# A decoder trunk's weight blocks shared by pairs of tiles in layer 1, with the expert dots and sums laid over other stretches

## The chip, the cores and the metric

The kernel runs on one core of a Trainium2 chip. The metric is the device time of one execution in microseconds; of the kernel before there are three runs and one profiled execution.

## What is computed

Two decoder layers over 512 tokens of width 1024, float32, and a final RMSNorm. Each layer has a token mixer (6 heads of forgetting attention, 4 of latent attention, 6 of stick-breaking attention, side by side) and then a PEER channel mixer, which picks experts for each token and fetches their rows from memory:

```python
for l in range(2):
    h = rms_norm(x, attn_norm_g[l]);  x = x + hybrid_mixer(h, w_in[l], ..., w_out[l])
    h = rms_norm(x, ffn_norm_g[l]);   x = x + peer_ffn(h, w_query[l], keys1[l], keys2[l], u[l], v[l])
out = rms_norm(x, final_norm_g)

def peer_ffn(h, ...):                       # 8 heads, 128 keys per half, 16 picks per head
    q = (h @ w_query).reshape(t, 8, 256)
    s1, s2 = q[..., :128] @ keys1.T, q[..., 128:] @ keys2.T
    # top 16 of each half, 256 sums, top 16 of them: 128 expert ids and gates per token
    act = einsum('cd,chkd->chk', x, u[ids])             # the "dots"
    a = gelu(act) * gates
    return einsum('chk,chkd->cd', a, v[ids])            # the "sums"
```

u and v have 16384 rows of 1024 floats in each layer. All attention is causal, so token tile i of 128 sees i + 1 blocks of keys.

## The kernel before

The work is cut into eight steps n: tiles 0 to 3 (128 tokens each) through layer 0, then the same four through layer 1 (n = 4 to 7). Each engine has its own program, written out by hand, and they meet at semaphores.

**A step's own chain.** SP loads 16 weight blocks (`BLOCKS`: seven of w_in, three of w_out, six of w_query; 1024 x 384 or 1024 x 256) into a ring of two slots, `w_ring`; a slot is loaded again when TensorE has finished the block before it. `mixer` multiplies the normed tile by the seven input blocks and makes the latent projections. `attention` goes through 16 heads; for head i, TensorE forms the scores, VectorE masks and reduces (`first`, and `second` for the stick-breaking heads), ScalarE takes exponentials, TensorE turns the result and multiplies it by v. `output` norms y (labels y, z), multiplies by three output blocks (wo) and norms again (ffn). `routing` multiplies by six query blocks, forms the key scores in two halves g, and VectorE picks the top 16 of 128 keys and of 256 sums for each half (`best16`), which gives 64 expert ids a half.

**The expert rows.** While step n runs, the experts of step n - 1 are worked off. GpSimd issues one indirect DMA for each of a tile's 128 picks: 128 tokens x 1024 floats, once from u and once from v. The destination is a ring of R = 16 buffers; G = 4 make a group, a tile has 32 groups of u and 32 of v. GpSimd's order is fixed: all u of tile m, all v of tile m, all u of tile m + 1. It waits for a free buffer, that is for a dot (u) or a sum (v) four groups back. VectorE takes the dot of each u row with the normed tile, which lies in PSUM as `acc` (L1230); ScalarE takes the Gelu (`weigh`), VectorE multiplies by the gates (`weights`), TensorE turns the coefficients (coT), ScalarE spreads them, and TensorE sums the v rows into `acc` (L678); `add_experts` adds it to x.

**Where in a step.** `POINTS` names 32 places in a step, and `rows(n, label)` in VectorE's and TensorE's programs works off at each place the groups that a table gives it:

```python
U_POINTS = POINTS.index("head3") + 1
V_FIRST = POINTS.index("head7")
U_AT = [[g for g in range(GROUPS) if g * U_POINTS // GROUPS == i] if i < U_POINTS else [] for i in range(len(POINTS))]
V_AT = [[] if i < V_FIRST else [g for g in range(GROUPS) if g * (len(POINTS) - V_FIRST) // GROUPS == i - V_FIRST]
        for i in range(len(POINTS))]
```

So VectorE takes a tile's 32 groups of dots over ten places, from "norm" to "head3" of the next step, and TensorE the 32 groups of sums over the places from "head7" to "last" of the same step. After step 7 only tile 7's dots and sums are left, and the final norm.

Of the kernel before, what the change touches and what calls it, by code (L numbers as in the profile page):

```python
# [71 lines left out]
def FIRST(n):  # L72

    return isinstance(n, int) and n == 0


def BLOCKS_SEEN(n):


    return n % TILES + 1  # L80


R = 16
G = 4
# [11 lines left out]
POINTS = (["norm", "fk", "fv", "cc", "sk", "sv", "cum", "kvup"]  # L96
          + [f"head{i}" for i in HEAD_POINTS] + ["y", "z", "wo", "ffn"]
          + ["g0a", "g0b", "g0c", "g0d", "g1a", "g1b", "g1c", "g1d", "last"])
assert len(POINTS) == 32, len(POINTS)


U_POINTS = POINTS.index("head3") + 1
V_FIRST = POINTS.index("head7")
U_AT = [[g for g in range(GROUPS) if g * U_POINTS // GROUPS == i] if i < U_POINTS else [] for i in range(len(POINTS))]
V_AT = [[] if i < V_FIRST else [g for g in range(GROUPS) if g * (len(POINTS) - V_FIRST) // GROUPS == i - V_FIRST]
        for i in range(len(POINTS))]
assert sum(U_AT, []) == sum(V_AT, []) == list(range(GROUPS))
# [22 lines left out]
class Places:  # L130
# [5 lines left out]
    def next(self, label):  # L136
        assert POINTS[self.i % len(POINTS)] == label, (POINTS[self.i % len(POINTS)], label)
        self.i += 1
        return (self.i - 1) % len(POINTS)


class Ring:
# [3 lines left out]
    def __init__(self, bufs, fills):  # L146
        self.bufs = bufs
        self.labels = [x for x, _ in fills]
        self.by = [e for _, e in fills]
        self.per = {e: self.by.count(e) for e in "av"}  # L150

    def slot(self, label):
        return self.labels.index(label) % self.bufs

    def full(self, n, label):
        return n * len(self.labels) + self.labels.index(label) + 1

    def done(self, n, label):

        i = self.labels.index(label)  # L160
        return n * self.per[self.by[i]] + self.by[:i].count(self.by[i]) + 1

    def before(self, n, label):

        i = self.labels.index(label) - self.bufs
        return None if i < 0 else (self.by[i], self.done(n, self.labels[i]))


PA = Ring(2, [("fq", "a"), ("fk", "a"), ("fv", "a"), ("cc", "v"), ("kf", "v"), ("sq", "a"), ("sk", "a"),
              ("sv", "a"), ("cum", "v"), ("qup", "v"), ("kvup", "a")]  # L170
# [1179 lines left out]
```

## Time and profile before

| | |
|---|---|
| three runs | 3293.49 us median, 3287.59 to 3297.42 |
| the profiled execution: its time, its span | 3292.73 us, 3290.7 us |
| busy: PE, DVE, ACT, POOL | 1866.4, 2002.5, 354.8, 1968.1 us |
| moved by DMA | 1273.85 MB, 387 GB/s over the span |
| TensorE's granted clock, mean | 0.741 of full speed |

Times are microseconds from the span's start. PE is TensorE, DVE VectorE, ACT ScalarE, POOL GpSimd. L1230 is line 1230 of the kernel. A row of the timeline is start, duration, engine, line, operation, out<-in, shapes, count, and in brackets the engine's idle time before it with what ended it; a matmul of float32 shows as two records. A row of a table by stretches is start:end, length, the busy time and the instructions of PE, PEld, DVE, ACT and POOL, the granted clock of TensorE (1.00 is full speed), the busy share of the 16 DMA engines, and GB/s.

### The profile page before, as it was taken

The page shows a single profiled execution, that of the slowest core. Times are in us where ns is not written, and L with a number is a line of the kernel's source. Part 1 is how long each engine was busy: PE and PEld are TensorE (multiplying, and loading weights), DVE is VectorE, ACT ScalarE, POOL GpSimd, SP SyncE. Part 2 cuts the span into 40 slices and gives each one's busy share as a digit, 9 for nine tenths or more (in the row PEclk, how much of TensorE's full clock was granted, in tenths as well). Part 3 has the DMA queues.
Part 4 walks back from the last instruction along what each step waited for, and adds up shares of the span by engine and source line. Part 5 has one row for each costly group of instructions (what it writes and reads, how often), then busy time and mean ns, then how long its engine had stood idle before and what let it go on. Part 6 is the DMA issues. An engine that isn't in the chain of part 4 may idle for free.

```text
span 3290.7 us, 30622 instructions
## 1 busy us (share of the span) xinstructions
PE 1866.4 (57%) x10529; PEld 1084.7 (33%) x10529; DVE 2002.5 (61%) x4889; ACT 354.8 (11%) x906; POOL 1968.1 (60%) x2096
## 2 busy tenths in 40 slices
PE   7733478537775387741686247853677538760054
PEld 5632225323344144431253222532334324430011
DVE  1397824887268861878329782488726886289800
ACT  1200110002100031000110011000210003100000
POOL 1035675666656566556756567466666656657775
PEclk9766589765897679775798658976589767885567
DMA  6369999999999999999999999999999999999998
GB/s 224 116 237 413 410 404 405 412 412 377 411 405 412 412 382 412 410 414 410 409 393 412 412 409 396 395 412 412 378 408 403 412 412 383 403 402 391 410 410 346
DMA packets 318074, 1273.85 MB, mean 387 GB/s; under 512 B 35809, under 2 KB 37601, under 8 KB 301537
## 3 DMA queue, kind: packets, MB, share of 16 engines
q0 software_dynamic: 294912, 1073.87, 82.3%
q1 hardware_dynamic: 23008, 198.03, 14.8%
q8 instruction: 85, 1.39, 0.2%
q14 instruction: 69, 0.56, 0.0%
HBM read 1269.66 MB, written 2.10 MB: 386 GB/s over the span
## 4 chain that ended last, share of the span: by engine, by line
DVE 33%; DMA 26%; PE 17%; POOL 14%; issue 6%; ACT 2%; DVEq 0%; POOLq 0%; ACTq 0%
DMA ring<-in_u_dram,stage_u 17%; DVE ring L1230 16%; POOL ring L438 9%; DMA ring<-in_v_dram,stage_v 6%; POOL ring L419 6%; PE acc L678 5%; PE pa L473 4%; PE pa L484 3%; DMA w_ring<-in_w_blocks_dram 2%; PE pb L460 2%; DVE top_i L1151 2%; DVE scr L1155 2%; DVE pos L1151 2%; DVE top L1148 2%; DVE scr L1189 1%
## 5 line engine op out<-in xcount | busy, mean ns | idle before, releaser
L438 POOL DMA_INDIRECT ring<-in_v_dram,stage_v x1024 | 984.3, 961 | 560.2 <-issue 282.8
L1230 DVE CUSTOM_DVE_ANT_0 ring<-ring,acc 128x1024 f32<-128x1024 f32 x1024 | 1208.4, 1219 | 181.7 <-DMA ring<-in_u_dram,stage_u 144.9
L419 POOL DMA_INDIRECT ring<-in_u_dram,stage_u x1024 | 965.1, 943 | 566.1 <-DVE dots L1230 296.5
L678 PE MATMUL acc<-ring,spread 128*32 128x512 f32 x4096 | 626.2, 746 | 314.8 <-DMA ring<-in_v_dram,stage_v 314.6
L473 PE MATMUL pa<-hT,w_ring 128*128 128x128 f32 x3584 | 448.1, 289 | 209.8 <-DVE scr L992 195.5
L473 PEld LDWEIGHTS pa<-hT,w_ring 128*128 128x128 f32 x3584 | 436.9, 204 | 244.8 <-issue 222.1
L678 PEld LDWEIGHTS acc<-ring,spread 128*32 128x32 f32 x4096 | 140.0, 125 | 698.0 <-issue 694.1
L484 PE MATMUL pa<-w_ring,hT 128*128 128x384 f32 (+1 forms) x768 | 284.7, 535 | 109.9 <-DMA w_ring<-in_w_blocks_dram 56.8
L484 PEld LDWEIGHTS pa<-w_ring,hT 128*128 128x128 f32 x768 | 166.2, 221 | 226.8 <-issue 91.0
L1148 DVE MAX8 top<-scr 128x8 f32<-128x128 f32 x256 | 52.7, 279 | 241.2 <-ACTq L862 240.6
L460 PE MATMUL pb<-consts,scr 128*128 128x128 f32 (+1 forms) x408 | 103.0, 375 | 87.8 <-DVEq L1043 81.1
L460 PE MATMUL pb<-consts,c_cur 128*6 128x128 f32 x8 | 2.9, 364 | 238.6 <-DVE c_cur L1016 238.6
L558 PE MATMUL pa<-kT_fox,qT_fox 64*128 64x128 f32 (+3 forms) x96 | 68.2, 812 | 107.3 <-DVE nmax L1058 100.6
L460 PEld LDWEIGHTS pb<-consts,scr 128*128 128x128 f32 (+1 forms) x408 | 62.9, 182 | 197.9 <-DVEq L1043 92.4
L1131 DVE TENSOR_TENSOR x_all<-x_all,pa 128x384 f32<-128x384 f32 (+1 forms) x24 | 12.2, 510 | 178.2 <-PE pa L484 178.2
L1235 DVE TENSOR_TENSOR x_all<-x_all,acc 128x1024 f32<-128x1024 f32 x8 | 9.7, 1215 | 160.3 <-PE acc L678 160.3
L411 POOL COPY stage_u<-ids 128x64 uint32<-128x64 uint32 x16 | 3.9, 245 | 172.0 <-DVE ids L1201 171.9
L1065 DVE SCALAR_TENSOR_TENSOR scr<-scr 128x128 f32<-128x128 f32 (+3 forms) x48 | 23.7, 493 | 132.2 <-PE pb L460 129.4
L707 PE MATMUL pb<-consts,gel 128*128 128x128 f32 x1 | 0.5, 475 | 163.5 <-DVE gel L1221 163.5
L809 ACT COPY scr<-pb 128x128 f32<-128x128 f32 (+3 forms) x128 | 53.9, 421 | 338.2 <-PE pb L460 338.2
L1230 DVE DVE_READ_ACCUMULATOR2_ANT dots<- 128x1 f32 x1024 | 84.7, 83 | 0.0
L460 PEld LDWEIGHTS pb<-consts,c_cur 128*6 128x6 f32 x8 | 0.7, 84 | 239.3 <-DVE c_cur L1016 239.3
(151 smaller groups left out, 1779.6 us busy)
## 6 DMA issues: line engine op xcount, KB each, us to landing
w_ring<-in_w_blocks_dram SPq DMA_DIRECT2D x104, 1536.0 KB, 9.2
w_ring<-in_w_blocks_dram SPq DMA_DIRECT2D x24, 1024.0 KB, 8.5
ring<-in_u_dram,stage_u POOLq DMA_INDIRECT x1024, 15.1
ring<-in_v_dram,stage_v POOLq DMA_INDIRECT x1024, 11.2
x_all<-in_x_dram SPq DMA_DIRECT2D x4, 512.0 KB, 13.2
out_dram<-x_all SPq DMA_DIRECT2D x4, 512.0 KB, 6.6
w_kf<-in_w_in_kf_dram SPq DMA_DIRECT2D x8, 152.0 KB, 10.7
ffn_gain<-in_ffn_g_dram SPq DMA_DIRECT2D x2, 512.0 KB, 12.4
```

Of the source, the lines that this page charges most:

```text
L419: pool.indirect_dma_start(out=ring[:, u_slot(i, j), :], out_offset=None, in_=u_d, in_offset=bass.IndirectOffsetOnAxis(ap=stage_u[:, i * G ...
L438: pool.indirect_dma_start(out=ring[:, v_slot(i, j), :], out_offset=None, in_=v_d, in_offset=bass.IndirectOffsetOnAxis(ap=stage_v[:, i * G ...
L460: mm = nc.tensor.transpose(pb[0:rows, PB.slot(label), i * P:(i + 1) * P], s, ident)
L473: mm = nc.tensor.matmul(pa[:, PA.slot(label), j * P:(j + 1) * P], block_of(i)[:, c, j * P:(j + 1) * P], hT[:, c, :], start=(c == 0), stop= ...
L484: mm = nc.tensor.matmul(pa[:, PA.slot(label), 0:w], hT[:, c, :], block_of(i)[:, c, :], start=(c == 0), stop=(c == KC - 1))
L558: nc.tensor.matmul(o, qT_fox[r, i // 2, :], kT_fox[r, i // 2, 0:w], start=True, stop=False)
L678: mm = nc.tensor.matmul(acc[j * QUAD:(j + 1) * QUAD, c * 512:c * 512 + 512], spread[:, q % 2, j, first:first + QUAD], ring[:, v_slot(i, j) ...
L809: nc.scalar.copy(pt[:, i % 2, 0:w], pb[:, PB.slot(f"p{i}"), 0:w]).then_inc(pb_free["a"], 1)
L1148: ins = nc.vector.max(v[:, a:b], s)
L1151: ins = nc.vector.max_index(i[:, a:b], v[:, a:b], s)
L1155: ins = nc.vector.match_replace(out=s, in_to_replace=v[:, a:b], in_values=s, imm_value=GONE)
L1230: nc.vector.tensor_tensor_reduce(row, row, acc[:], 1.0, 0.0, ALU.mult, ALU.add, dots[:, i * G + j:i * G + j + 1]).then_inc(s_dot, 1)
```

## The change

The steps are grouped by `PLAN`. In layer 0 nothing is grouped; in layer 1 tiles 4 and 5 go through as one step, and 6 and 7 as another. Such a pair loads each weight block once, and TensorE uses it for both tiles before the slot is free. Within a pair the mixer, the output blocks and the query blocks alternate between the tiles, the attention of the first tile with its y norm comes ahead of the second's, and VectorE routes half 0 of both tiles and then half 1 of both.

`PHASES` says for each tile at which places, now counted over all steps, its dots run from and to, where its Gelu lies, and where its sums run from and to. Tiles 0 to 5 have an entry. Tiles 6 and 7 have none; they form `TAIL` and are worked off after the last step, one behind the other. (In `PHASES` the first number of a place is the index of the group of steps: 0 to 3 for the single tiles, 4 for the pair (4,5), 5 for the pair (6,7).)

Further: h_dot is gone, since the normed tile is formed again from x when its dots begin (`open_acc`, VectorE writes `acc` itself, ScalarE's copy is gone); h lies in the scratch tile `scr`; GpSimd's copies of the ids into stage_u and stage_v are gone and the ids are double-buffered; slices by register (`bass.ds`) are constants; the gain of the ffn norm is loaded by a semaphore of its own; semaphore counts come from lists instead of n times a constant.

```diff
+PLAN = [(0,), (1,), (2,), (3,), (4, 5), (6, 7)]
+WHERE = {n: (s, t) for s, ts in enumerate(PLAN) for t, n in enumerate(ts)}
...
+def places_of(ts):
+
+    return (["norm", "fk", "fv", "cc", "sk", "sv"]
+            + [f"{x}{t}" for t in range(len(ts)) for x in ("cum", "kvup")]
+            + [x for t in range(len(ts)) for x in [f"head{i}.{t}" for i in HEAD_POINTS] + [f"y{t}", f"z{t}"]]
+            + ["wo", "ffn"]
+            + [f"g{g}{x}{t}" for g in range(2) for t in range(len(ts)) for x in "abcd"] + ["last"])
...
+PHASES = {
+    0: ((1, "norm"), (1, "head14.0"), (1, "head15.0"), (1, "wo"), (2, "fv")),
+    1: ((2, "cc"), (2, "y0"), (2, "z0"), (2, "ffn"), (3, "cum0")),
+    2: ((3, "kvup0"), (3, "z0"), (3, "z0"), (3, "g0a0"), (4, "sv")),
+    3: ((4, "cum0"), (4, "head14.0"), (4, "head15.0"), (4, "head1.1"), (4, "last")),
+    4: ((5, "norm"), (5, "kvup1"), (5, "kvup1"), (5, "head5.0"), (5, "y0")),
+    5: ((5, "z0"), (5, "head14.1"), (5, "head15.1"), (5, "wo"), (5, "last")),
+}
+TAIL = [m for m in range(STEPS) if m not in PHASES]
...
+for m_, (u0_, u1_, w_, v0_, v1_) in PHASES.items():
+    for at_, a_, b_ in ((U_AT, u0_, u1_), (V_AT, v0_, v1_)):
+        a_, b_ = PLACES.index(a_), PLACES.index(b_) + 1
+        for g_ in range(GROUPS):
+            at_[PLACES[a_ + g_ * (b_ - a_) // GROUPS]].append((m_, g_))
+    WEIGH_AT[PLACES[PLACES.index(w_)]] = m_
+    GATE_AT[PLACES[PLACES.index(w_) + 1]] = m_
+    TURN_AT[PLACES[PLACES.index(w_) + 1]] = m_
+    ADD_AT[v1_] = m_
...
                     if i >= WSLOTS:
-                        sp.wait_ge(pa_full, PA.full(n, BLOCK_FILLS[i - WSLOTS]))
-                    elif not FIRST(n):
-                        sp.wait_ge(pa_full, PA.full(n - 1, BLOCK_FILLS[i - WSLOTS]))
+                        sp.wait_ge(pa_full, PA.full(ts[-1], BLOCK_FILLS[i - WSLOTS]))
+                    elif s:
+                        sp.wait_ge(pa_full, PA.full(last, BLOCK_FILLS[i - WSLOTS]))
...
                 if i % (GROUPS // 2) == 0:
-                    k = i // (GROUPS // 2)
-                    pool.wait_ge(s_ids, 2 * m + k + 1)
-                    pool.wait_ge(s_dot, m * PICKS + (k + 1) * HALF)
-                    nc.gpsimd.tensor_copy(stage_u[:, k * HALF:(k + 1) * HALF], ids[:, k * HALF:(k + 1) * HALF]
-                                          ).then_inc(s_stage_u, 1)
-                    pool.wait_ge(s_stage_u, 2 * m + k + 1)
+                    pool.wait_ge(s_ids, ROUTE_NO[m, i // (GROUPS // 2)])
...
+            def routing(ts):
...
+                def query(i):
+                    for n in ts:
+                        pe.wait_ge(pb_free["a"], PB.done(n, "gT1"))
+                        cols_T(n, 10 + i, f"wq{i}")
...
+                query(0)
+                rows("g0a0")
+                query(1)
+                rows("g0b0")
+                query(2)
+                for t in range(len(ts)):
+                    key_scores(t, 0)
+                query(3)
+                rows("g0c0")
+                query(4)
+                rows("g0d0")
+                query(5)
+                if len(ts) == 2:
+                    for x in "abcd":
+                        rows(f"g0{x}1")
+                rows("g1a0")
+                key_scores(0, 1)
+                for x in "bcd":
+                    rows(f"g1{x}0")
+                if len(ts) == 2:
+                    rows("g1a1")
+                    key_scores(1, 1)
+                    for x in "bcd":
+                        rows(f"g1{x}1")
...
+            for m in TAIL:
+                turn_coef(m)
+                for i in range(GROUPS):
+                    sum_rows(m, i)
...
+            def open_acc(m):
+
+                nc.vector.scalar_tensor_tensor(
+                    out=acc[:], in0=x_all[:, m % TILES, :], scalar=ffn_scale[:, m:m + 1], in1=ffn_gain[:],
+                    op0=ALU.mult, op1=ALU.mult).then_inc(s_hot, 1)
+                dve.wait_ge(s_hot, m + 1)
...
+            for s, ts in enumerate(PLAN):
+                mixer(ts)
+                for t, n in enumerate(ts):
+                    attention(t, n)
+                output(ts)
+                for g in range(2):
+                    for t, n in enumerate(ts):
+                        routing(t, n, g)
+                for t, n in enumerate(ts):
+                    hand_over(t, n)
+                after = PLAN[s + 1] if s + 1 < len(PLAN) else ()
+                for t, n in enumerate(after[:1]):
+                    norm_in(t, n)
+                    norm_out(t, n)
+                rows("last")
...
+            for m in TAIL:
+                for i in range(GROUPS):
+                    dot_rows(m, i)
+                weights(m)
+                if m == STEPS - 1:
+                    for t in range(TILES - 1):
+                        final_norm(t)
+                add_experts(m)
```

## Rows read from the trace of the kernel before

**Rows 1.** The page's head and its DMA part.

```profile
span 3290.7 us, 30622 instructions
...
DMA packets 318074, 1273.85 MB, mean 387 GB/s; under 512 B 35809, under 2 KB 37601, under 8 KB 301537
...
q0 software_dynamic: 294912, 1073.87, 82.3%
```

**Rows 2.** The page's DMA issues: queue, count, KB each, median us to landing.

```profile
w_ring<-in_w_blocks_dram SPq DMA_DIRECT2D x104, 1536.0 KB, 9.2
...
w_ring<-in_w_blocks_dram SPq DMA_DIRECT2D x24, 1024.0 KB, 8.5
...
w_kf<-in_w_in_kf_dram SPq DMA_DIRECT2D x8, 152.0 KB, 10.7
```

**Rows 3.** The table by stretches: step 0, step 1, step 7, the end.

```profile
0.00:216.00 216.00, 131.26 (x732) 107.48 (x732) 88.08 (x352) 35.20 (x109) 26.35 (x33) 0.79 0.49 184
...
216.00:603.00 387.00, 226.21 (x1292) 131.91 (x1292) 245.67 (x611) 40.51 (x111) 241.30 (x257) 0.75 0.99 396
...
2562.00:2954.00 392.00, 246.67 (x1388) 144.19 (x1388) 258.52 (x609) 50.42 (x111) 248.82 (x263) 0.76 1.01 404
...
2954.00:3283.00 329.00, 93.25 (x513) 19.70 (x513) 159.43 (x274) 7.88 (x17) 226.76 (x243) 0.61 0.99 395
```

**Rows 4.** The table by stretches: a seam, sums of step 1, dots of step 2.

```profile
401.00:413.00 12.00, 9.15 (x33) 6.75 (x37) 4.26 (x17) 7.68 (x22) 6.55 (x7) 0.50 1.03 410
...
413.00:599.00 186.00, 140.00 (x932) 70.52 (x924) 79.77 (x291) 20.96 (x55) 118.00 (x124) 0.89 1.02 405
...
606.00:791.00 185.00, 81.37 (x332) 54.98 (x332) 157.99 (x288) 10.26 (x30) 115.45 (x125) 0.64 1.02 412
```

**Rows 5.** VectorE's timeline, step 4: first of 12 dots, and what follows them.

```profile
1534.27 1.22 DVE L1230 CUSTOM_DVE_ANT_0 ring<-ring,acc 128x1024 f32<-128x1024 f32 x1 [2.30 <-ACT kT_mla L779]
...
1547.97 0.28 DVE L1058 CUSTOM_DVE_ANT_0 scr<-pa,consts 128x128 f32<-128x128 f32 x1
```

**Rows 6.** TensorE's timeline, step 0: output blocks, query blocks.

```profile
110.11 16.51 PE L484 MATMUL pa<-w_ring,hT 128*128 128x384 f32 x48 [0.78 <-DVE hT L1121]
...
133.40 16.86 PE L473 MATMUL pa<-hT,w_ring 128*128 128x128 f32 x128 [0.67 <-ACT hT L845]
```

**Rows 7.** TensorE's timeline, step 4: two sum groups, a projection block, one sum group.

```profile
1703.28 3.64 PE L678 MATMUL acc<-ring,spread 128*32 128x512 f32 x32
...
1721.55 5.62 PE L473 MATMUL pa<-hT,w_ring 128*128 128x128 f32 x48
...
1746.42 3.35 PE L678 MATMUL acc<-ring,spread 128*32 128x512 f32 x16 [5.01 <-DMA ring<-in_v_dram,stage_v]
```

**Rows 8.** VectorE's timeline, step 0: where its stages begin and end.

```profile
62.22 0.17 DVE L1016 COPY c_cur<-pa 128x6 f32<-128x6 f32 x1 [13.74 <-PE pa L519]
...
67.67 0.23 DVE L1044 COPY scr<-scr 128x128 f32<-128x128 f32 x1
...
70.98 0.29 DVE L1058 CUSTOM_DVE_ANT_0 scr<-pa,consts 128x128 f32<-128x128 f32 x1 [3.08 <-PE pa L559]
...
99.17 0.22 DVE L1097 RECIPROCAL rinv<-rsum 128x10 f32<-128x10 f32 x1 [0.43 <-ACT scr L802]
...
109.36 0.69 DVE L1121 TENSOR_TENSOR hT<-pb,gT_out 128x512 f32<-128x512 f32 x1 [0.16 <-PE pb L460]
...
126.66 0.42 DVE L1131 TENSOR_TENSOR x_all<-x_all,pa 128x256 f32<-128x256 f32 x1 [3.28 <-PE pa L484]
...
154.09 1.64 DVE L1148 MAX8 top<-scr 128x8 f32<-128x128 f32 x8 [23.09 <-ACTq L862]
...
212.94 0.20 DVE L1201 CAST ids<-ids_f 128x64 uint32<-128x64 f32 x1
```

**Rows 9.** VectorE's timeline, step 7: one stick-breaking head to the next.

```profile
2793.62 0.69 DVE L1080 TENSOR_TENSOR scr<-scr 128x512 f32<-128x512 f32 x1
...
2798.54 0.69 DVE L1080 TENSOR_TENSOR scr<-scr 128x512 f32<-128x512 f32 x1
```

More of the change, by code:

```diff
@@ L842, in routing, with output @@
-            def routing(n):
-                for j in range(2):
-                    take(n, PB, pb_full, f"gT{j}")
-                    nc.scalar.copy(hT[:, 4 * j:4 * j + 4, :].rearrange("p a n -> p (a n)"), pb[:, PB.slot(f"gT{j}"), :]
-                                   ).then_inc(pb_free["a"], 1)
+                rsqrt(NORM_NO[n, "y"], stat[:, t, 16:19], stat[:, t, 20:23])
+                places(f"y{t}")
+                places(f"z{t}")
+            def output(ts):
+                places("wo")
+                for t, n in enumerate(ts):
+                    act.wait_ge(pa_free["v"], PA.done(n, "wo2"))
+                    squares(x_all[:, n % TILES, :], stat[:, t, 0:1], junk).then_inc(s_ss, 1)
+                    act.wait_ge(s_ss, NORM_NO[n, "ffn"])
+                for t, n in enumerate(ts):
+                    rsqrt(NORM_NO[n, "ffn"], stat[:, t, 4:5], stat[:, t, 8:9])
@@ L848, in queries, with routing @@
+            def routing(ts):
+                for t, n in enumerate(ts):
+                    for j in range(2):
+                        take(n, PB, pb_full, f"gT{j}")
+                        nc.scalar.copy(hT[:, t, 4 * j:4 * j + 4, :].rearrange("p a n -> p (a n)"),
+                                       pb[:, PB.slot(n, f"gT{j}"), :]).then_inc(pb_free["a"], 1)
+                places("ffn")
                 def queries(i):
                     w = BLOCKS[10 + i][2]
-                    take(n, PA, pa_full, f"wq{i}")
@@ L901, in _ @@
             act.wait_ge(s_zero, 10 + DEPTH)
-            def step(n):
-                mixer(n)
-                attention(n)
-                output(n)
-                routing(n)
-                assert links[0] == ACT_LINKS, links
-                norm_squares(n + 1, (n + 1) % TILES)
-                links[0] = 0
-                rsqrt(n + 1, 1, stat[:, 4:5], stat[:, 8:9])
-                act.wait_ge(s_acc_free, n + 1)
-                act.wait_ge(s_h, 4 * n + 4)
-                nc.scalar.copy(acc[:], h_dot[:]).then_inc(s_hot, 1)
@@ L930, in _ @@
[L930 to L936 removed]
+            for t, n in enumerate(PLAN[0]):
+                norm_in(t, n)
+            act.wait_ge(s_load, NLOADS)
+            for s, ts in enumerate(PLAN):
+                mixer(ts)
+                for t, n in enumerate(ts):
+                    attention(t, n)
+                output(ts)
+                routing(ts)
+                for t, n in enumerate(PLAN[s + 1] if s + 1 < len(PLAN) else []):
+                    norm_in(t, n)
@@ L1256, in _ @@
             dve.sem_inc(s_dot, PICKS)
-            dve.sem_inc(s_acc_free, 1)
-            def step(n):
-                mixer(n)
-                attention(n)
-                output(n)
-                routing(n)
-                rows(n, "g1d")
-                rows(n, "last")
-                hand_over(n)
-                assert links[0] == DVE_LINKS, links
-                links[0] = 0
-                norm(n + 1)
-                if not FIRST(n):
-                    add_experts(n - 1)
-                crossed(n)
```

1080 lines of the change are left out of this document (561 added, 519 removed).

## The prediction

> **What bounds the kernel now.** I read the page's head and its queues first [rows 1]: 1273.85 MB in a span of 3290.7 us, 1073.87 MB of it in the queue that GpSimd feeds (the expert rows). The issues [rows 2] say how often: 128 weight blocks in eight steps, 16 a step. The step table comes next [rows 3]. Step 0 has no expert rows to fetch and moves 184 GB/s; step 1 lasts 387 us at 396 GB/s, step 7 392 us at 404, those between are like them, and the end, where only tile 7's rows are left, lasts 329 us. So after 216 us the transfers set the time, and the engines' chain fits under them. The third view cuts step 1 to 2 at its seams [rows 4]: 12 us between the last dot and the first sum (heads 4 to 6 and the Gelu), 186 us of sums, 185 us of dots, with the DMA share at 1.01 to 1.03 in all of them. A seam costs nothing because the ring holds 16 rows ahead.
>
> The units. A row group (4 rows of 128x1024 f32) is 2.10 MB: 5.12 us at 410 GB/s, 164 us for a tile's 32 groups, twice a tile. A step's weights are 1/8 of 188.7 MB and 0.156 MB for w_kf [rows 2]: 23.7 MB, 58 us, 3.7 us a block. On VectorE 12 dots fit between 1534.27 and 1547.97 [rows 5]: 1.142 us each, 146 us a tile, so the dots beat their transfers by only 18 us. A sum group takes 1.82 us of TensorE (two in 3.64) and a projection block 5.6 us for one tile [rows 7]; three output blocks together take 16.51 [rows 6].
>
> **What is removed.** Tiles 5 and 7 share tile 4's and 6's blocks: 2 x 23.7 MB less. At 410 GB/s that is 116 us, if nothing else changes. The u and v rows stay: 1073.7 MB. The stage copies of GpSimd, ScalarE's eight copies of h_dot into acc and the dynamic slices go too. They lie beside transfers that run at 1.01 or more, so I count them at 0 (bounds 0 and, at a microsecond a tile for a copy that would be waited for, -8 us). VectorE instead writes acc itself ahead of each tile's dots; that lies in the seams below, where the ring's 20 us cover it in steps 1 to 3 (1 us a tile if they don't).
>
> **What is moved.** Transfers can only fill time while somebody frees ring slots. GpSimd's list is still u then v of each tile in order, so a stretch in which neither dots nor sums advance holds its queue after 4 groups (20 us). I count the groups that PHASES puts into each step: step 1 57, step 2 58, step 3 64, the pair (4,5) 77, the pair (6,7) 128, after them 128. Transfers alone would need 350, 355, 386, 452, 713 and 655 us (58 us of weights in each step): 2911. With step 0's 216 and 8 at the end it is 3135. The kernel before by this count is 216 + 7 x 386 + 328 + 8 = 3252 against 3290.7 measured, some 5.5 us a step too low.
>
> SP's queue: a slot is now free only when the second tile has used its block (the wait on ts[-1]), and behind that wait stand all later blocks. A block then lasts TensorE 11 us for two tiles, and a load lands in 9.2 us at the median [rows 2], so in the pairs the other slot's use covers it: 0. Without that cover it would be up to 5 us a block.
>
> Now the chain of each step against its transfers.
>
> Steps 1 to 3. Dots now run on through the attention. VectorE's work among them is about 13 us in the mixer (5.7 from 62.22 to 67.67 [rows 8], an estimate of as much for the latent norm, 2 of waits) and, for heads of 256 to 512 columns, 20 to 25 us: a stick-breaking head of 512 columns is 4.9 us with its waits [rows 9], of which 3.9 are VectorE's. 146 + 35 is 181 us, under the 185 to 195 us that the rows and 9 blocks take. The seams grow: last dot, norm of y, three output blocks, for step 2 the ffn norm too: 30 to 36 us [rows 6, 8] against 20 of ring and 8 to 12 of weights. I add 10, 6 and 15 us: 360, 361, 401.
>
> The pair (4,5), stretch by stretch:
> a. Mixer, TensorE alone: 14 blocks of 5.5, hT and kf 9 (estimate), and 13 groups of sums 24: 110 us. Transfers need 94.
> b. Dots of tile 3 from cum0 to head14.0: 146, the two small up-projections and tile 4's heads (28 us for 16 of them alone, 70.98 to 99.17 [rows 8], about 11 of it VectorE's) 28: 174 us, VectorE full.
> c. Seam: head 15, Gelu, y's norm 10 us (99.17 to 109.36), two heads: 20 us.
> d. The first 13 groups of sums beside tile 5's heads and its y: heads of 256 columns need 35 us unloaded (estimate between the 28 of 128 columns and 4.9 a head at 512 [rows 8, 9]); with 1.8 us of sums on TensorE between them, and the norm, 69 us. 9 groups have to land in it: 46.
> e. Output blocks of two tiles 30 (16.51 for one, with a wait for a block in it), the ffn norms 11 (6.7 for one tile, 126.66 to 133.40 [rows 6, 8]), 2 groups: 43 us.
> f. Routing. TensorE needs 34 us for the first three query blocks of two tiles and the scores (16.86 us for one tile [rows 6]); then VectorE routes four half tiles in order, 29.4 us each (154.09 to 212.94 is two of them [rows 8]): 118. With the hand-over and the next norm 160 us. The 17 groups and 8 blocks in it need 117, and before its last query block TensorE passes only four places, one group each. Behind key_scores(1, 1) on TensorE stand the last four places of sums: it waits for ScalarE's copy of the scores before, and that for VectorE's third half tile; GpSimd waits behind the sums.
> Sum 576 us for 452 us of transfers: 124 us in which the queue is held. In the kernel before the same 59 us of routing per tile lie under 186 us of sums, so they cost nothing; here two tiles' routing lies behind one tile's sums.
>
> The pair (6,7) has two tiles of rows. Dots of tile 4 with the mixer: 178 (VectorE 146 + 32; transfers 170). Seam 21. Sums of tile 4 in the attention: 145, by transfers. y's norm with add_experts and acc 12 (here sums end and dots begin around it). Dots of tile 5 beside 512-column heads: 172. Seam with both output projections: 51. Sums of tile 5 from "wo" on: 92 us until the last query block, then 18 groups: 182 (VectorE's routing is through by 174). Sum 761, 48 over its transfers.
>
> After the last step two tiles are left where one was: 655 us by [rows 3] (one takes 329 us, its end included).
>
> **Sum.** 216 + 360 + 361 + 401 + 576 + 761 + 655 + 8 = 3338 us. Against the profiled execution's span of 3290.7 it is 47 more. Its own time, 3292.7, stands 0.8 below the median 3293.5, so the metric is forecast at 3340; the spans below are within 2 us of it. Put otherwise: 116 us of transfers are saved, and some 165 us of new held queue are bought.
>
> What no row shows: two tiles' instructions in one step, and how much of a tile's chain hides beside the other's. Lower bound for the pair (4,5): transfers alone, 452 us (every stretch covered). Upper bound: nothing hidden, a to f with neither dots nor sums 386 us, 146 of dots, and 77 groups x 1.82 of sums: 672 us. I take 576, since a, b and f (444 us of it) are each one engine's busy time from rows, where nothing is left to hide. For the pair (6,7) the same gives 713 to 800.
>
> The Trainium skill (Perfetto Trace Analysis, Identifying the Most-Contended Engine) says that the gain comes from unloading the engine that is most contended. By that the time is that of rival 1. The trace agrees on which one it is: 1.01 to 1.03 of the DMA engines in [rows 4]; in step 0, at 0.49 [rows 3], the same rule names none.
>
> **Rivals.**
> 1. The transfers stay the bound everywhere: 3135 + 39 (the 5.5 us a step that my count misses) = 3174 us. For it: seven steps in a row ran so [rows 3]. Against it: step 0's chain, and b and f above. 0.08.
> 2. The pairs hide more than I grant. Place: e and f of the pair (4,5), and the second seam of (6,7). TensorE's queries of one tile run beside the other's norm, sums advance there, and GpSimd is held only 60 us in the first pair and 20 in the second: 3338 - 64 - 28 = 3246. It decides (faster by 0.3%) when the two pairs together stay under 1280 us; my sum has 1337. 0.22, on the faster side.
> 3. It is as I worked it out: 3338, own range 3300 to 3375. 0.50.
> 4. TensorE slower in the pairs. The granted clock is 0.50 (1.2 GHz) in the 12 us after a stretch in which TensorE waited for VectorE's dots [rows 4], and a lone group of sums behind a wait for its rows took 3.35 us instead of 1.82 [rows 7]. With sums spread one by one over 32 places, and hT and output blocks starting cold, c to f grow by 40 to 60 us: 3390. 0.15.
> 5. Half of rival 2's hiding: 3292, no difference. 0.05.
>
> **From the cases to the numbers.** 0.3% (10 us) is about what this kernel's measurement can tell from no change. Slower: 0.47 of 3, all of 4: 0.62. Same: 0.03 of 3, 0.05 of 5 and 0.02 of 2: 0.10. Faster: 0.20 of 2 and 0.08 of 1: 0.28. The range reaches from rival 2's lower end to rival 4: 3235 to 3390.
>
> **What the profile after would show.** 1226 MB, 96 blocks. Steps 1 to 3 near 360, 361 and 401 us at 400 GB/s or more. If I am right, the pair (4,5) stands out: about 576 us at some 320 GB/s (185 MB), dots of tile 3 back to back (DVE full), GpSimd waiting on sums in the routing, then 655 us at 410 GB/s from the last step on. Wrong: a first pair under 520 us, or steps 1 and 2 over 380 us each (the seams are dearer than I think).

## The result, and the profile after

The median is 3444.39 us (3442.13 to 3447.69, four runs), against 3290.64 us for the kernel before, run beside it: a ratio of 1.0465, 95% interval 1.0445 to 1.0486, so 154 us slower. The forecast was 3340, range 3235 to 3390: the sign holds, the time lies outside.

First the page's head and its DMA part after, to be read against [rows 1, 2].

```profile
span 3445.6 us, 30500 instructions
...
DMA packets 313176, 1226.34 MB, mean 356 GB/s; under 512 B 35264, under 2 KB 36800, under 8 KB 300736
...
q0 software_dynamic: 294912, 1073.87, 79.3%
...
w_ring<-in_w_blocks_dram SPq DMA_DIRECT2D x78, 1536.0 KB, 9.1
...
w_ring<-in_w_blocks_dram SPq DMA_DIRECT2D x18, 1024.0 KB, 5.5
...
ring<-in_u_dram,ids POOLq DMA_INDIRECT x1024, 9.8
```

The blocks are 96 instead of 128 and the megabytes 47.5 less, as the diff says. Yet 1226 MB now take 155 us longer. Next, the waits of GpSimd after, the engine that issues the rows (line waited for and its releaser; us in total, times, longest).

```profile
POOL ring L500 <- PE acc L752: 430.5, 83, 45.7
...
POOL ring L486 <- DVE dots L1354: 232.1, 94, 43.1
...
POOL ring L486 <- PE acc L752: 33.9, 9, 16.1
POOL ring L500 <- DVE dots L1354: 28.3, 13, 8.2
```

That is 725 us of waiting for the sums (L752) or the dots (L1354) to free a slot. In the kernel before, the same four waits have 271.5, 296.5, 2.4 and 1.5 us, 572 together. The difference, 153 us, is within 2 us the slowdown.

Where does it lie? The table by stretches, after: step 0, steps 1, 2, 3, the pair (4,5), the pair (6,7), the end (columns as in [rows 3]).

```profile
0.00:217.00 217.00, 131.32 (x731) 107.75 (x731) 88.39 (x356) 34.73 (x107) 26.23 (x32) 0.78 0.49 183
217.00:575.00 358.00, 212.49 (x1147) 134.71 (x1147) 242.29 (x608) 40.07 (x110) 205.18 (x216) 0.71 0.93 372
575.00:970.00 395.00, 243.95 (x1276) 144.46 (x1276) 248.10 (x609) 44.90 (x110) 230.18 (x241) 0.70 0.96 379
970.00:1385.00 415.00, 261.67 (x1352) 158.23 (x1352) 254.59 (x612) 50.15 (x111) 234.22 (x247) 0.70 0.95 370
1385.00:1972.00 587.00, 362.95 (x2275) 229.85 (x2267) 328.79 (x961) 71.13 (x212) 306.11 (x323) 0.76 0.87 337
1972.00:2777.00 805.00, 501.84 (x2728) 291.00 (x2728) 503.42 (x1217) 92.57 (x216) 484.56 (x509) 0.72 0.90 354
2777.00:3445.00 668.00, 179.92 (x1027) 39.25 (x1027) 322.61 (x546) 13.85 (x32) 470.62 (x500) 0.64 1.00 400
```

Step 4 begins at about 1385 us in both kernels. Both, cut there; first before, then after:

```profile
0.00:1385.00 1385.00, 845.97 (x4752) 523.31 (x4752) 843.91 (x2177) 172.03 (x441) 758.33 (x810) 0.76 0.93 367
1385.00:3290.00 1905.00, 1020.42 (x5777) 561.37 (x5777) 1158.57 (x2713) 182.72 (x465) 1209.73 (x1287) 0.73 1.01 402
```

```profile
0.00:1385.00 1385.00, 849.42 (x4502) 545.15 (x4506) 833.37 (x2183) 169.84 (x438) 695.80 (x734) 0.72 0.88 344
1385.00:3445.00 2060.00, 1044.72 (x6030) 560.09 (x6022) 1154.82 (x2722) 177.56 (x460) 1261.29 (x1331) 0.71 0.92 364
```

Up to 1385 us the kernel after has moved 344 x 1385 = 476 MB, the one before 508: 32 MB behind, 78 us at 410 GB/s, and no weight has been shared yet. From there it has 16 MB less to move (47 saved, 32 owed). At 410 GB/s its 750 MB would take 1829 us; it needs 2060, so 231 us are lost, where the kernel before loses 1905 - 1868 = 37. Sum: 78 owed, 194 more lost, 116 saved: +156. So two parts of like size, 78 us each by this cut: the layout of dots and sums in steps 1 to 3, and what comes from step 4 on, pairs and their own seams together.

The single steps at their seams and dots. After: seam of step 1 (cut in three), dots of tile 1, seam, dots of tile 2, seam. Compare [rows 4].

```profile
410.00:420.00 10.00, 4.20 (x17) 3.53 (x17) 6.50 (x14) 5.23 (x9) 4.29 (x4) 0.50 0.96 365
420.00:430.00 10.00, 4.17 (x12) 2.87 (x13) 3.69 (x12) 2.67 (x11) 0.00 (x0) 0.50 0.02 9
430.00:445.00 15.00, 14.84 (x50) 9.05 (x52) 1.24 (x3) 0.00 (x0) 0.00 (x0) 0.90 0.41 135
642.00:825.00 183.00, 91.60 (x311) 60.80 (x309) 173.88 (x327) 27.15 (x67) 119.69 (x124) 0.55 1.01 394
825.00:859.00 34.00, 20.04 (x65) 13.18 (x65) 10.08 (x28) 7.55 (x19) 3.74 (x4) 0.75 0.62 226
1071.00:1259.00 188.00, 92.72 (x260) 57.02 (x259) 179.32 (x320) 30.03 (x62) 116.47 (x123) 0.51 0.94 352
1259.00:1289.00 30.00, 20.96 (x85) 16.47 (x85) 4.65 (x12) 6.10 (x12) 4.74 (x6) 0.72 0.68 265
```

After the last dot GpSimd issues one more group (x4), the DMA engines stay full for about 10 us, and then they move 9 GB/s. Idle time is length times (1 - GB/s / 410): 21, 15 and 11 us in the seams (the first by its whole, 35 us at 165 GB/s), 11, 7 and 27 us in the dots of tiles 0, 1, 2 (that of tile 0 lasts 193 us at 386). With 11 us in the sums that is 103 us in steps 1 to 3.

In the dots of tiles 1 and 2 VectorE is busy 174 of 183 and 179 of 188 us: it sets the pace. Rows then lie landed in the ring and wait for their dot, so fewer are under way. The median time from issue to landing in these two stretches after (642 to 825, 1071 to 1259), and in step 2's dots before (606 to 791), shows it:

```profile
ring<-in_u_dram,ids POOLq DMA_INDIRECT x112, 10.9
```

```profile
ring<-in_u_dram,ids POOLq DMA_INDIRECT x112, 6.5
```

```profile
ring<-in_u_dram,stage_u POOLq DMA_INDIRECT x113, 15.1
```

The transfers need less time than VectorE there, since few weight blocks are left to load. SP's timeline in the window of tile 1's dots after (642 to 825), and in that of step 2 before (606 to 791, as in [rows 4]):

```profile
646.12 17.10 SPq L447 DMA_DIRECT2D w_ring<-in_w_blocks_dram  x3
```

```profile
613.38 80.81 SPq L375 DMA_DIRECT2D w_ring<-in_w_blocks_dram  x7
```

Three blocks against seven; in the dots of tile 2 after there is one, issued at 1258.68, when the last dot is done.

### The profile page after: what moved, and what is told of

Its sections match the earlier page's. It is cut to its first block, busy times and chain, and to the rows that moved or that the text cites. A ratio compares the mean times of both kernels' runs of the same rounds, so it can differ in the third digit from the quotient of the medians.

```text
span 3445.6 us, 30500 instructions
## 1 busy us (share of the span) xinstructions
PE 1894.1 (55%) x10528; PEld 1105.2 (32%) x10528; DVE 1988.2 (58%) x4904; ACT 347.4 (10%) x897; POOL 1957.1 (57%) x2064
## 4 chain that ended last, share of the span: by engine, by line
DVE 34%; PE 23%; DMA 19%; POOL 14%; issue 7%; ACT 2%; DVEq 0%; POOLq 0%; ACTq 0%
DVE ring L1354 22%; DMA ring<-in_v_dram,ids_T 13%; POOL ring L500 10%; PE pa L535 7%; DMA ring<-in_u_dram,ids 6%; PE acc L752 6%; PE pa L546 5%; POOL ring L486 4%; PE pb L522 2%; DVE top_i L1273 1%; DVE scr L1199 1%; DVE scr L1277 1%; PE pa L629 1%; PE pa L628 1%; DVE pos L1273 1%
## 5 line engine op out<-in xcount | busy, mean ns | idle before, releaser
L500 POOL DMA_INDIRECT ring<-in_v_dram,ids_T x1024 | 977.6, 955 | 743.7 <-PE acc L752 430.5
L486 POOL DMA_INDIRECT ring<-in_u_dram,ids x1024 | 968.6, 946 | 720.2 <-issue 281.0
L1354 DVE CUSTOM_DVE_ANT_0 ring<-ring,acc 128x1024 f32<-128x1024 f32 x1024 | 1191.8, 1216 | 56.1 <-DMA ring<-in_u_dram,ids 31.4
L752 PE MATMUL acc<-ring,spread 128*32 128x512 f32 x4096 | 635.6, 755 | 405.6 <-DMA ring<-in_v_dram,ids_T 405.5
L535 PE MATMUL pa<-hT,w_ring 128*128 128x128 f32 x3584 | 435.3, 285 | 17.6 <-DMA w_ring<-in_w_blocks_dram 6.1
L752 PEld LDWEIGHTS acc<-ring,spread 128*32 128x32 f32 x4096 | 140.6, 127 | 825.0 <-issue 817.1
L522 PE MATMUL pb<-consts,scr 128*128 128x128 f32 (+1 forms) x600 | 154.7, 400 | 448.9 <-ACT scr L898 288.1
L522 PEld LDWEIGHTS pb<-consts,scr 128*128 128x128 f32 (+1 forms) x600 | 102.0, 198 | 562.5 <-ACT scr L898 313.4
L546 PE MATMUL pa<-w_ring,hT 128*128 128x384 f32 (+1 forms) x768 | 261.6, 502 | 36.4 <-DVE scr L1111 16.4
L628 PE MATMUL pa<-kT_fox,qT 64*128 64x128 f32 (+3 forms) x96 | 65.6, 783 | 59.2 <-DVE nmax L1179 54.1
L636 PE MATMUL pa<-kT_sb,qT 64*128 64x128 f32 (+3 forms) x96 | 62.7, 750 | 44.6 <-DVE nmax L1179 24.7
L1354 DVE DVE_READ_ACCUMULATOR2_ANT dots<- 128x1 f32 x1024 | 83.5, 82 | 0.0
L1179 DVE CUSTOM_DVE_ANT_0 scr<-pa,consts 128x128 f32<-128x128 f32 (+3 forms) x80 | 37.2, 487 | 69.0 <-PE pa L629 41.1
```

The source lines that it names most:

```text
L486: pool.indirect_dma_start(out=ring[:, u_slot(i, j), :], out_offset=None, in_=u_d, in_offset=bass.IndirectOffsetOnAxis(ap=ids[:, m % 2, i * ...
L500: pool.indirect_dma_start(out=ring[:, v_slot(i, j), :], out_offset=None, in_=v_d, in_offset=bass.IndirectOffsetOnAxis(ap=ids_T[:, m % 2, i ...
L522: mm = nc.tensor.transpose(pb[0:rows, PB.slot(n, label), i * P:(i + 1) * P], s, ident)
L535: mm = nc.tensor.matmul(pa[:, PA.slot(n, label), j * P:(j + 1) * P], block_of(i)[:, c, j * P:(j + 1) * P], hT[:, WHERE[n][1], c, :], start ...
L546: mm = nc.tensor.matmul(pa[:, PA.slot(n, label), 0:w], hT[:, WHERE[n][1], c, :], block_of(i)[:, c, :], start=(c == 0), stop=(c == KC - 1))
L628: nc.tensor.matmul(o, qT_fox[t][r, i // 2, :], kT_fox[r, i // 2, 0:w], start=True, stop=False)
```

## The experiments

All times are medians; the ratios are against the kernel before, which gave 3294.13, 3292.15, 3293.18 and 3294.17 us beside the four groups of runs. The expectations stand as written before each run. The tables of places are shortened: `m` stands for every tile.

**single_near: the new code without pairs, tiles laid as close as before.**

```
-PLAN = [(0,), (1,), (2,), (3,), (4, 5), (6, 7)]
+PLAN = [(0,), (1,), (2,), (3,), (4,), (5,), (6,), (7,)]
-PHASES = ...
+PHASES: m: ((m+1,"norm"), (m+1,"head3.0"), (m+1,"head3.0"), (m+1,"head7.0"), (m+1,"last")), m = 0..6
```

> The changed kernel's code with no pairs (PLAN of eight single steps) and each tile's dots and sums over the places of the kernel before: dots from norm to head3, Gelu, sums from head7 to last of the same step. Theory A (the loss lies in the pair steps' own chain and in the wide seams between a tile's dots and sums; the rewritten code costs nothing): 3290 us, within 10. Theory B (the rewrite itself costs: VectorE writes acc, h shares the scratch tile, one more wait in each norm): 10 us or more in each step, 3360 or more.

3288.20 us, ratio 0.999 (0.9978 to 1.0002), as expected. The rewritten parts (`open_acc`, ids without stages, constant slices) together cost nothing. This kernel is the base of the others.

**single_far: the same, with the wide layout in every step.**

```
+PHASES: m: ((m+1,"cc"), (m+1,"y0"), (m+1,"z0"), (m+1,"ffn"), (m+2,"fv"))
```

Here and in all single_mid kernels tile 0 begins at "norm" and tile 6 ends at "last".

> No pairs, but every tile's dots and sums over stretches like those of the changed kernel's tile 1: dots from cc to y, Gelu after y, sums from the ffn norm to the fv block of the next step. Theory A: the seam of some 34 us, in which nothing frees ring slots, and dots that run among the attention's work cost 10 to 20 us in each of seven steps: 3340 to 3420. Rival (the ring's 16 rows and the weight blocks cover a seam of that length): 3290 to 3310, and then the pairs alone carry the loss.

3457.17 us, 1.0503 (1.0485 to 1.052): 169 us more than single_near, with no pair at all, and 37 above the end of what I expected. By the stretches, step 1 and its seam (last dot to first sum) in single_far, then the same in single_near:

```profile
217.00:628.00 411.00, 253.36 (x1388) 153.84 (x1392) 243.14 (x612) 41.77 (x113) 234.95 (x248) 0.71 0.94 375
415.00:448.00 33.00, 20.70 (x69) 13.53 (x73) 8.48 (x24) 7.84 (x20) 3.68 (x4) 0.76 0.57 221
```

```profile
217.00:604.00 387.00, 224.37 (x1293) 131.57 (x1294) 246.70 (x611) 40.04 (x110) 241.18 (x254) 0.76 0.99 395
400.00:413.00 13.00, 8.38 (x29) 6.46 (x29) 5.63 (x18) 7.34 (x20) 7.49 (x8) 0.50 1.03 409
```

A seam of up to 13 us is covered (409 GB/s); one of 30 to 35 us is not, and step 1 grows by 24 us. At 410 GB/s its seam loses 15 us; its dots (198 us at 379 GB/s) and sums (180 us at 397) lose 15 and 6, where single_near loses 11 and 3 (183 us at 386, 191 us at 404). So the seam is about two thirds of it.

**seam5_near: only the second seam of the pair (6,7) made short.**

```
-    5: ((5, "z0"), (5, "head14.1"), (5, "head15.1"), (5, "wo"), (5, "last")),
+    5: ((5, "z0"), (5, "head7.1"), (5, "head7.1"), (5, "head10.1"), (5, "last")),
```

> The changed kernel with tile 5's entry alone changed: its dots end at head 7 of tile 7 instead of head 14, Gelu there, its sums begin at head 10 instead of after the output blocks. Theory A: the second seam of the pair (6,7), 50 us at 131 GB/s in the profile, shrinks to some 20 us: 3444 - 25 to 35 = 3409 to 3419. Rival (the pair is bound by its own chain and not by who frees the ring): no change, 3444.

3454.27 us, 1.0497 (1.0475 to 1.0519): 10 us more than the kernel after, where I expected 3409 to 3419. The stretches of seam5_near, the seam and the sums behind it:

```profile
2518.00:2532.00 14.00, 11.93 (x35) 6.96 (x39) 8.15 (x17) 9.48 (x18) 7.78 (x8) 0.50 1.03 408
2532.00:2761.00 229.00, 185.18 (x1295) 113.59 (x1287) 122.90 (x463) 29.55 (x62) 116.31 (x121) 0.90 0.84 316
```

The seam is 14 us and covered, where the kernel after has 50 us at 131 GB/s. But the sums then take 229 us at 316 GB/s, where the kernel after has 191 us at 366, and the pair ends no earlier. Behind its last sum TensorE waits until VectorE, still routing, takes the ids of tile 6 (L1368):

```profile
2786.53 0.47 PE L740 MATMUL yp<-consts,ids_f 128*128 128x128 f32 x1 [25.22 <-DVEq L1368]
```

So the pair's own chain (heads, output blocks, two tiles' routing) decides; the idle time has only moved.

**pairs_near: the pairs kept, the layout close everywhere.** PLAN as in the change; PHASES 0 to 2 as in single_near, 4 as in the change, 5 as in seam5_near, and

```
+    3: ((4, "norm"), (4, "kvup1"), (4, "kvup1"), (4, "head5.0"), (4, "last")),
```

> The changed kernel's pairs, with every seam short: tiles 0 to 2 as in the kernel before, tile 3 with dots from norm to the second up-projection and sums from head 5 on, tile 5 as in seam5_near. Theory A: steps 1 to 3 391 us each, the pair (4,5) some 490 (its chain with 64 groups instead of 77), the pair (6,7) 780, the end 668: 3320 to 3345, so the pairs still lose 1 to 2%. Rival (the wide seams are the whole loss and the pairs' saved 116 us then show): under 3240.

3382.35 us, 1.028 (1.0261 to 1.0299), 37 above the end of what I expected. The close layout wins back 62 us of the 154; the pairs alone cost 94 against single_near. Its stretches: pair (4,5), pair (6,7), end.

```profile
1386.00:1896.00 510.00, 325.68 (x2022) 221.53 (x2022) 332.06 (x961) 71.17 (x212) 247.79 (x262) 0.79 0.83 324
1896.00:2713.00 817.00, 489.36 (x2728) 280.84 (x2728) 506.99 (x1216) 92.41 (x216) 486.31 (x512) 0.73 0.90 354
2713.00:3380.00 667.00, 187.32 (x1027) 39.79 (x1027) 323.43 (x545) 13.86 (x32) 466.20 (x496) 0.62 0.99 394
```

At 410 GB/s the two pairs would need 403 and 705 us: 107 and 112 us lost in them, 219 together, for 116 saved.

The trace shows where 59 of the 219 us lie: in a seam of the other kind, from the last sum of tile 3 to the first dot of tile 4, while VectorE is still routing the pair. GpSimd's wait there, in pairs_near and then in the kernel after, and the stretch in pairs_near:

```profile
1913.78 0.94 POOL L486 DMA_INDIRECT ring<-in_u_dram,ids  x1 [63.42 <-DVE dots L1354]
```

```profile
1989.87 0.94 POOL L486 DMA_INDIRECT ring<-in_u_dram,ids  x1 [43.12 <-DVE dots L1354]
```

```profile
1857.00:1919.00 62.00, 16.70 (x112) 16.04 (x113) 55.39 (x177) 4.11 (x11) 4.00 (x5) 0.57 0.05 18
```

For 62 us the DMA engines move 18 GB/s while VectorE is busy 55 us. In single_near no wait for dots from 1385 us to the end of step 7 is longer than 7.8 us.

**after_thin and single_thin: what a byte of weights costs.** In layer 1 only the first quarter of each block is fetched, in the kernel after and in single_near; TensorE works as before, on stale data.

```
+                    part = KC * w // 4 if layer == 1 else KC * w
-                    sp.dma_start(w_ring[:, i % WSLOTS, 0:KC * w], ...
+                    sp.dma_start(w_ring[:, i % WSLOTS, 0:part], ...
```

> The changed kernel, but in layer 1 only the first quarter of each weight block is fetched (the rest of a slot keeps what was there, so the products of layer 1 are others): 35 MB less, all of it in the two pair steps, 86 us at 410 GB/s; the compute instructions are the same. Theory A (the pair steps are bound by the engines' own chain): 0 to 25 us less than the changed kernel, 3420 to 3445. Rival (the pair steps are bound by their transfers, only at a worse rate): 70 us or more less, under 3375.

> single_near with the same thinning of layer 1's blocks (again other products in layer 1): 71 MB less over four single steps, 173 us at 410 GB/s. Theory A (single steps with the near places are bound by transfers, with a chain not far under them): 100 to 173 us less, 3115 to 3190. Rival (no step is bound by transfers alone): under 50 us less, over 3240.

after_thin 3424.39 us, 1.0398 (1.0374 to 1.0423): 20 us for 35 MB, 86 us of transfers. single_thin 3186.38 us, 0.9673 (0.9649 to 0.9696): 102 us for 71 MB, 173 us of transfers. Both are as expected. A saved byte returns a quarter of its time in the pairs and over half in single steps.

**after_short: the dots made cheap.** The dots of tiles 3, 4 and 5 run over 128 of the 1024 columns; their rows are fetched whole.

```
+                    cols = 128 if m in (3, 4, 5) else D
-                    row = ring[:, u_slot(i, j), :]
+                    row = ring[:, u_slot(i, j), 0:cols]
```

> The changed kernel, but each dot of tiles 3, 4 and 5 (those taken inside the pair steps) goes over 128 of the 1024 columns, so those activations are others; the rows are still fetched whole. It takes some 0.85 us from each of 384 dots, 325 us of VectorE's time in the pair steps. Theory A: in the stretches with dots the rows' own landing is right behind (5.1 us a group against 4.6 us of dots), so only the attention's work among the dots is saved: 30 to 90 us less, 3355 to 3415. Rival (VectorE's time alone makes the pair steps): 200 us or more less, under 3245.

3400.57 us, 1.0326 (1.0312 to 1.0341): 44 us less than the kernel after, as expected. VectorE's pace in the pairs' dots is part of the price.

**after_route and single_route: the routing made short.** In layer 1 the first stage takes the best 8 and not 16, some 49 us less on VectorE in four tiles.

```
-                for a, b in ((0, 8), (8, 16)):
+                for a, b in ((0, 8),) if short else ((0, 8), (8, 16)):
```

> The changed kernel, but in layer 1 the top 16 of 128 keys are found only to the first 8 (the second half of each list keeps older values, so other experts are picked): no match_replace, no second max and index there. Of VectorE's routing 6.1 us go from each half tile (157.99 to 164.10 in the timeline), 24 us from each pair step, all in the stretch in which VectorE works alone: 49 us. Theory A (a pair step is bound by its own chain, and its routing is on it): 40 to 49 us less, 3395 to 3405. Rival (something else holds a pair step, such as GpSimd's queue behind the sums): under 15 us less, over 3430.

> single_near with the same shorter search in layer 1 (other experts there): 12 us of VectorE's routing go from each of four single steps, 49 us too. Theory A: there the routing lies under the sums' transfers and costs nothing: no change, 3280 to 3292. Rival: 40 us less, under 3250.

single_route 3284.88 us, 0.9979 (0.9964 to 0.9994), 3 below single_near: in single steps the routing is covered, as expected. after_route 3424.75 us, 1.0403 (1.0385 to 1.0421): 20 us less, where one theory said 40 to 49 and its rival under 15. Its stretches show why it lies between:

```profile
1388.00:1949.00 561.00, 357.80 (x2247) 228.99 (x2247) 304.78 (x801) 70.63 (x210) 302.57 (x317) 0.77 0.89 347
1949.00:2749.00 800.00, 495.59 (x2728) 287.56 (x2728) 479.05 (x1056) 92.64 (x216) 480.83 (x504) 0.73 0.90 354
```

The pair (4,5) is 26 us shorter (561 against 587): routing binds there. GpSimd's wait of 43.1 us behind it has become

```profile
1966.14 0.94 POOL L486 DMA_INDIRECT ring<-in_u_dram,ids  x1 [23.79 <-DVE dots L1354]
```

which is 19 us less, where the kernel gains 20. The pair (6,7) gains only 5 us (800 against 805): there the sums of tile 5 go on nearly as long as the routing.

**single_mid: a third layout.** Long dots from "cc", but both seams short.

```
+PHASES: m: ((m+1,"cc"), (m+1,"head7.0"), (m+1,"head7.0"), (m+1,"head10.0"), (m+2,"fv"))
```

> single_far with the same lag into the next step (dots from cc on, sums to the fv block of the step after) but with the seam inside the attention: dots end at head 7, sums begin at head 10, instead of y and ffn. It asks what of single_far's 169 us is the seam and what the lag. Theory A, as amended (the seam that crosses y, the output blocks and the ffn norm leaves the queue without free slots for 20 us a tile): 3290 to 3320. Rival (dots and sums that lie over a step's boundary and over the attention cost by themselves): 3380 or more.

3272.68 us, 0.9941 (0.9919 to 0.9964): 16 us under single_near and the fastest of the kernels that do the whole work, 0.6% under the kernel before and 17 us below what I expected. Its seam of 9 us runs at 409 GB/s. Dots that begin late in the mixer are no fault. Against single_far two things are changed at once, the seam and the end of the dots, so the run alone does not say which of them won the 184 us; by the stretches above it is mostly the seam.

**single_near_r8: the ring halved (R = 8 instead of 16) in single_near.**

> single_near with a ring of 8 row buffers instead of 16, so GpSimd can be 2 groups ahead and not 4. If the ring's reserve is what covers a seam, the two seams of 12 and 7 us a tile show now, and the landing time of some 10 us no longer fits under two groups: 3400 or more. If a seam was free for another reason (the weight blocks fill it): 3290 to 3310.

3972.33 us, 1.2069 (1.204 to 1.2098), step 1 466 us at 326 GB/s. It is not only the seams that suffer: with nothing but tile 7's dots to do, 100 us at the end (3600 to 3700) run at 360 GB/s, against 410 in single_near (3000 to 3100).

**pairs_mid: the pairs with single_mid's places.** PHASES 0 to 2 as there, 4 and 5 as in pairs_near, and

```
+    3: ((4,"cc"), (4,"head7.0"), (4,"head7.0"), (4,"head10.0"), (4,"last")),
```

> single_mid's places with the changed kernel's pairs: tiles 0 to 2 as in single_mid, tile 3 with dots from cc to head 7 of tile 4, sums from head 10 to the end of the pair, tiles 4 and 5 as in seam5_near. It is the pairs' price on the best layout found. Theory A (each pair saves 58 us of transfers and holds the queue for longer than that): single_mid's 3273 plus 40 to 110, 3313 to 3383. Rival (the pairs pay once no wide seam is left): under 3240.

3384.99 us, 1.0283 (1.0268 to 1.0298): 112 us above single_mid, just above my range's end. GpSimd's wait between the pairs is 58.4 us here. On either base the pairs cost about 100 us.

**single_mid_b, _c, _d: how sensitive the places are.** Against single_mid: b has dots from "sk" and sums to "cc" of the next step; c has dots to "head5.0" and sums from "head9.0"; d only sums from "head9.0".

```
b: ((m+1,"sk"), (m+1,"head7.0"), (m+1,"head7.0"), (m+1,"head10.0"), (m+2,"cc"))
c: ((m+1,"cc"), (m+1,"head5.0"), (m+1,"head5.0"), (m+1,"head9.0"), (m+2,"fv"))
d: ((m+1,"cc"), (m+1,"head7.0"), (m+1,"head7.0"), (m+1,"head9.0"), (m+2,"fv"))
```

> single_mid with the dots two places later at their start (from sk, not cc) and the sums running to the next step's cc block instead of fv. Theory A: the transfers set the time as in single_mid, so the split of the mixer between sums and dots matters little: 3262 to 3283. Rival (the balance of the mixer's stretch is what single_mid gained): over 3290.

> single_mid with the seam two heads earlier: dots end at head 5, sums begin at head 9. The seam is one head pair longer in places and lies in the shorter latent heads; Theory A: 3265 to 3285, since the seam stays under some 15 us. Rival (where the seam lies decides, not how long it is): over 3290.

> single_mid with the sums from head 9 instead of head 10, so the seam is one head shorter. Theory A (amended after single_mid_c: the seam is already under the ring's reserve): within 8 us of single_mid's 3273. Rival (how the sums are spread over the later places decides, as single_mid_c's 36 us suggest): 3290 or more, or 3260 or less.

b 3283.44 us, 0.9969 (0.996 to 0.9978), at the end of its range; c 3308.65 us, 1.0046 (1.0031 to 1.0061), where I expected 3265 to 3285; d 3293.72 us, 0.9998 (0.9989 to 1.0006), where I expected 3265 to 3281 and the rival said 3290 or more. So one head's shift of the sums costs 21 us. TensorE's timeline (start, duration; in brackets the idle time and its releaser), in single_mid_d around a step's end, then in single_mid:

```profile
1758.67 3.64 PE L753 MATMUL acc<-ring,spread 128*32 128x512 f32 x16 [2.27 <-DMA ring<-in_v_dram,ids_T]
...
1765.40 0.45 PE L741 MATMUL yp<-consts,ids_f 128*128 128x128 f32 x1 [3.09 <-DVEq L1323]
...
1780.72 3.64 PE L753 MATMUL acc<-ring,spread 128*32 128x512 f32 x32
```

```profile
1743.99 1.93 PE L753 MATMUL acc<-ring,spread 128*32 128x512 f32 x16 [1.73 <-DMA ring<-in_v_dram,ids_T]
1745.85 0.33 PE L741 MATMUL yp<-consts,ids_f 128*128 128x128 f32 x1
...
1755.19 3.64 PE L753 MATMUL acc<-ring,spread 128*32 128x512 f32 x32
```

In single_mid 9 us lie between the step's last sum and the next step's first, in single_mid_d 18 us, since there TensorE must first wait for VectorE's last ids (L1323). By the stretches the 20 us from 1763 on run at 299 GB/s in single_mid_d; single_mid has 413 and 418 in the 40 us from 1745 on. The same shows at every step: in single_mid_d TensorE waits for L1323 before the ids of all 8 tiles, 64.6 us in all, in single_mid before two, 44.1 us in all (42 of them in step 0). That is 20 us more waiting for a kernel 21 us slower. The step boundary is a seam like the others. In single_mid_c the like stretch has 277 GB/s; how its other 15 us split was not settled.

## Why the prediction was wrong

Of the 107 us between the sum (3338) and the span (3445.6), 46 lie in steps 1 to 3, 11 in the pair (4,5), 44 in the pair (6,7) and 6 in step 0 and the end.

**Step 0, step 1, the end.** Step 0 and the end are right: 217 against 216, and 668 against 655 + 8. Step 1, 358 against 360, is right by luck: I counted 350 us of transfers and 10 lost, and the stretch shows 133 MB, 325 us, and 33 lost.

**Steps 2 and 3.** 395 and 415 against 361 and 401. The failed step is "the seams grow ... 30 to 36 us against 20 of ring and 8 to 12 of weights", with its premise that the ring holds 16 rows ahead. The length of the seams was right (35, 34, 30 us); the cover was not. Behind dots that run at VectorE's pace a row lands 10.9 and 6.5 us after its issue (tiles 1 and 2, median), against 15.1 before: what the dots freed has mostly landed when they end. Ahead of the seam of step 1 the last v rows issued (370 to 410 us, 12 rows) landed in 8.3 us, before (361 to 401) in 11.3. About 10 us of transfers are left, not 20, and the seam of 12 us in [rows 4] was too short to show 20. The weights are no cover either: the 9 GB/s say that no block loads there.

**Dots against their transfers.** I set 181 us of VectorE against "the 185 to 195 us that the rows and 9 blocks take" (by my own units it is 164 + 33 = 197). VectorE's side was near (183 and 188 us), the blocks were not: 3 and 0 of them in the windows of tiles 1 and 2. So the dots bind there, and lose 7 and 27 us. In steps 1 to 3 together I granted 31 us of lost time and 103 were lost. Only 46 of these 72 show in their sum (1168 against 1122), as I had also counted 11 MB too much into them (447, by 1091 us of transfers, against 436 by the stretches). Steps 1 to 3 ran at 372, 379 and 370 GB/s, not at 400 or more, and step 2 passed the 380 us that I had named as a sign that the seams are dearer.

**The pair (4,5).** 587 us against 576, mechanism and size near, though it moved 198 MB and not 185, and so lost 105 us and not 124. The stretches a to f were 122, 170, 25, 105 (d and e), 165 against 110, 174, 20, 112, 160. TensorE stands idle 38 us at the end of its routing, until VectorE is through with its own and takes the ids of tile 4 (L1368), in this row of TensorE's timeline after:

```profile
1977.39 0.47 PE L740 MATMUL yp<-consts,ids_f 128*128 128x128 f32 x1 [37.81 <-DVEq L1368]
```

after_route confirms that the routing binds there (-26 us). Two slips in my sums are of 2 us each: 216 + 7 x 386 + 328 + 8 is 3254, not 3252, and the terms of stretch e (30, 11 and two groups of 1.82) make 45, not 43.

**The pair (6,7).** 805 against 761. Three terms were too small. Dots of tile 4 took 200 us with what lies before them, not 178: the first 18 us of the step still belong to GpSimd's wait of 43 us for the first dot, for which my sum had no term here (in the first 13 nothing is fetched at all: DMA share 0.00). The sums in the attention took 156, not 145, the last stretch 191, not 182. In each I laid work of two tiles side by side; what made the last two longer was not tested. The 50 us of the second seam were forecast (51), but seam5_near shows that to add it was only half the truth: with the seam gone the pair ends no earlier, as the chain behind it decides.

**Terms at 0.** The stage copies, the copy of h_dot and the dynamic slices: right as a whole, by single_near. The wait on `ts[-1]` in the pairs was not tested alone, but between 1385 and 2777 us the trace after has no wait of TensorE for a weight block.

**Rivals.** Rival 1 (transfers only, 3174) is refuted by after_thin: at a quarter of a byte's transfer time they don't set the pairs' time. The Trainium skill (Perfetto Trace Analysis, Identifying the Most-Contended Engine) says to unload the engine that is most contended. The trace agrees for single steps: the DMA share is 1.01 to 1.03 in [rows 4], and single_thin gains 102 us. In the pairs the highest share is still that of the transfers (0.87 and 0.90, against 0.63 at most for TensorE and VectorE), yet after_thin gains 20 us of 86; there the measurement decides, not the share. I wrote that in step 0 the rule names none; a highest share there is too (TensorE, 131 of 216 us), it is only a lower one. Rival 2 (3246) is refuted: the pairs took 1392 us, not under 1280. Rival 5 (3292), half of it, falls too. Rival 3, my own case, had 3300 to 3375 and missed by 69 us. Rival 4 (3390, a slower TensorE) was nearest in time, but not by its mechanism: it had c to f of the first pair 40 to 60 us longer, and they took 295 us against 292. The granted clock was 0.76 and 0.72 in the pairs, and TensorE's busy time 1894 us against 1866.

**What stays open.** The price of a pair is not split further than this: the routing before the next tile's first dot (43 to 63 us of waiting), some dots (-44 us in after_short), some chain in the attention. pairs_near lay 37 us above my expectation: its pairs took 510 and 817 us where I had 490 and 780. The wait of 63 us between them is part of that; the rest was not explained.

## What to carry to other kernels

A shared load pays only where the transfers set the time after sharing too: put a number on the work that it bunches together, and test a byte's price in the new form, not in the old one. A ring's cover at a seam is what is still in flight when the stretch before it ends, to be read from the time from issue to landing, and it shrinks when the consumer, not the transfer, paces that stretch. Count which transfers remain in each window, not only per step, and look at a step's boundary as a seam too: the longest wait of all lay there, where one tile's sums were done and the next tile's dots had to wait for the routing of the pair.

## What the runs showed of the hardware

The rows need many fetches in flight: with 8 buffers instead of 16 the transfers of step 1 fell from 395 to 326 GB/s and the kernel took 21% longer. A row landed 10.9 and 6.5 us after its issue (median of two stretches of dots) where VectorE set the pace and 15.1 us where the transfers did. The same 10528 matmul records kept TensorE busy for 1863.1 us in single_near and 1925.5 us in single_far, where the granted clock of step 1 was 0.71 instead of 0.76.
